# Sixteen modulation blocks of layer two placed in layer one's up projection

## The chip, the cores and the metric

The kernel runs on one core of a Trainium2 chip. The metric is the device time of one execution in microseconds (us). PE is the matmul engine, PEld its weight loads, DVE the vector engine, ACT the scalar engine, POOL the GpSimd engine, SP the engine that issues most DMAs. Every number is an fp32 number; a matmul on plain fp32 operands leaves two records on PE in the trace.

## The reference

Two trunk layers work on 384 tokens: 128 context tokens and 256 latent tokens, held side by side with two gap columns, 386 columns in all. For each layer `l` and each of the two condition vectors

```
m = silu(c) @ ada_w[l] + ada_b[l]            # 6 x 1024: sh1, sc1, g1, sh2, sc2, g2
h = rmsnorm(x, norm_mix_pre) * (1 + sc1) + sh1
z = h @ w_in                                 # mixer: RWKV-7, neighbourhood attention, retention
x = x + g1 * rmsnorm(merged @ w_out, norm_mix_post)
h2 = rmsnorm(x, norm_ffn_pre) * (1 + sc2) + sh2
u = dwconv3(h2 @ w_up);  val, gate = split(u)
x = x + g2 * rmsnorm((gelu(gate) * val) @ w_down, norm_ffn_post)
```

The modulation `m` depends on the condition vectors only, not on `x`. Its first third (sh1, sc1) is needed by the first norm of a layer.

## The kernel before, in words

Activations lie with channels on the partitions: eight tiles of 128 channels x 386 columns. All weights come as one stream of blocks of 128 x 1024 numbers (512 KB), 200 blocks a layer, through a ring of five slots. SP issues the loads in order (`sync`, L441 to L455): before it loads a block it waits until PE has read the block five places earlier. Block kinds in order: 16 first modulation blocks (`ADA0`), 2 shared ones, 4 pairs of heads with 18 each (10 dense, 8 late modulation), 36 of the merge, 8 of the output projection, 44 of the up projection (`UP0`), 22 of the down projection.

Dense blocks are "split": ACT copies the slot rounded into one of three buffers (`split`, L990), POOL writes the remainder back into the slot (`low`, L1740, two subtractions of 512 columns), and PE does three matmuls of 128x386 per 128x128 weight tile (`three`, L491), 24 for a block with eight tiles (`dense`, L499). ACT splits block j + 3 after it has taken block j's result. Modulation blocks are used as they are: the two silu'd condition vectors are the stationary operand, 128x2, and the block streams past it.

The first modulation (L576 to L588) takes 16 blocks, in two halves of eight. In each half, two matmuls of 512 columns a block, into two groups of output partitions, add up over the eight blocks. Between the blocks PE does the sums of squares of the norm (`sum_squares`, a matmul with a matrix of ones for each of eight squares that ACT makes, L1009): in layer one they follow blocks 4 to 11, in layer two blocks 8 to 15. Then ACT copies four rows (`mod_rows`, L1015), PE transposes them (`mod_turned`, L558), DVE adds the bias and makes `scale1` (L1459). The late modulation (`ada_late`, L563) does its blocks as four matmuls of 256 columns in four groups of output partitions.

At the boundary of the layers DVE makes the last reciprocal of layer one (`rstd_of(3)`), adds the residual in four pairs of tiles (`residual`, L1394); ACT squares each pair as it comes; PE sums; ACT takes the root; DVE the reciprocal (`rstd_of(0)`, L1420), then, in layer two, the modulation's scale, then the eight normed tiles, in turn with the remainders of the modulated ones (`normed_and_low`, L1467). ACT scales, shifts and rounds each (`modulate`, L979), with the splits of the first three dense blocks before and between. PE goes through the first three dense blocks together as the tiles come (`dense3`, L509), after some warming matmuls on constants (`keep_warm`, L548). The middle of a layer has the same sequence around the second norm, with no modulation blocks in it.

Each engine's instructions stand in the order in which this program writes them; semaphores carry what one engine waits for from another.

Of the kernel before, what the change touches and what calls it, by code (L numbers as in the profile page):

```python
# [23 lines left out]
ALU = mybir.AluOpType  # L24
# [3 lines left out]
P = 128  # L28
# [32 lines left out]
SPLIT_OF = {b: j for j, b in enumerate(SPLIT)}  # L61

# [19 lines left out]
NCN = 0  # L82
# [66 lines left out]
def trunk(nc, xin, wstream, prm_d, pk_d, cc_d, const_d, x_out, nak, nav, srw, srt):  # L149
    ctx = ExitStack()  # L150
    with ctx:
# [189 lines left out]
        with nc.Block() as block:  # L341
# [18 lines left out]
            def block_in(b):  # L360

                return w_loaded[b % RING].h, 16 * ((turn[0] * BLOCKS + b) // RING + 1)
# [69 lines left out]
            def _(sp):  # L432
# [3 lines left out]
                for layer in range(DEPTH):  # L436
                    turn[0] = layer
                    plain = 0
                    if layer == 0:
                        sp.dma_start(prm[:, :], prm_d[0]).then_inc(S["prm_in"].h, 16)  # L440
                    for b in range(BLOCKS):  # L441
                        old = b - RING
                        if layer == 0 and b == PAIR0:
                            sp.dma_start(const[:, 256:NCN], const_d[:, 256:NCN]).then_inc(S["const_in"].h, 16)
                        if layer == 0 and old < 0:
                            pass
                        elif old < 0 or old in SPLIT_OF:
                            sp.wait_ge(*read_up(SPLIT_OF[old] if old >= 0 else old))
                        else:
                            plain += 1  # L450
                            sp.wait_ge(*after("w_used", plain))
                        s_ = b % RING
                        sp.dma_start(ring[:, s_ * 1024:(s_ + 1) * 1024], wstream[layer, b]).then_inc(w_loaded[s_].h, 16)
                        if layer + 1 < DEPTH and old == DOWN0 + 4:
                            sp.dma_start(prm[:, :], prm_d[layer + 1]).then_inc(S["prm_in"].h, 16)  # L455
# [7 lines left out]
            def _(pe):  # L463
                pe.wait_ge(S["const_in"].h, 16)
                for layer in range(DEPTH):
# [25 lines left out]
                    def three(out, j, c, src, first, last, sig):  # L491

                        hi, lo = src
                        a, b = high(j)[:, c * P:(c + 1) * P], wlo[SPLIT[j] % RING][:, c * P:(c + 1) * P]
# [68 lines left out]
                    def ada_late(p, i):  # L563
# [5 lines left out]
                        if j == 0:  # L569
                            loaded(b)  # L570
                        mm(psz[32 * j:32 * j + 2, (ZP + ZPP * p + 19) % 2, 0:256], cs[:, k, :],
                           ring2[b % RING][:, j // 2, 256 * (j % 2):256 * (j % 2) + 256],
# [372 lines left out]
            def _(act):  # L945
                act.wait_ge(S["cleared"].h, 4)
                act.wait_ge(S["cc_in"].h, 16)
                for layer in range(DEPTH):
# [41 lines left out]
                    def split(j):  # L990
# [7 lines left out]
                        run(high(j), ring[:, b % RING * 1024:(b % RING + 1) * 1024], sig="w_hi")  # L998
# [16 lines left out]
                    def mod_rows():  # L1015
                        for j in range(4):
                            act.wait_ge(*after("row_done", j + 1))
# [12 lines left out]
                    mod_rows()  # L1030
# [284 lines left out]
                    for i in range(FT + 2):  # L1315
# [29 lines left out]
            def _(dve):  # L1345
# [4 lines left out]
                for layer in range(DEPTH):  # L1350
# [68 lines left out]
                    ts(omka, prm[:, PRM["k_a"]:PRM["k_a"] + 4], -1.0, 1.0, op1=ALU.add)  # L1419
                    rstd_of(0)  # L1420
# [26 lines left out]
                    def both(name):  # L1447
                        return prm[:, PRM[name]:PRM[name] + KT].unsqueeze(2).to_broadcast([P, KT, 2])

                    def mod_of(q):  # L1450

                        dve.wait_ge(*after("ada_done", q + 1))
                        for j in range(4):
                            m = 16 * q + 4 * j
                            tt(mod[:, m:m + 4], psw[:, 1 + q, :].rearrange("p (c r) -> p c r", c=4)[:, :, 32 * j:32 * j + 2],
                               prm[:, PRM["ada_b"] + m:PRM["ada_b"] + m + 4].unsqueeze(2).to_broadcast([P, 4, 2]), ALU.add)
                        L.settle()

                    mod_of(0)  # L1459
                    stt(scale1, mod[:, 8:16], 1.0, both("mix_pre"), op0=ALU.add, sig="mod_ready")  # L1460
# [267 lines left out]
            def _(pool):  # L1728
                for layer in range(DEPTH):
# [10 lines left out]
                    def low(j):  # L1740

                        pool.wait_ge(*after("w_hi", j + 1))
                        a = SPLIT[j] % RING
# [209 lines left out]
```

## Time and profile before

| | us |
|---|---|
| median of 3 runs | 2026.86 (2025.47 to 2027.21) |
| profiled execution, device time | 2030.75 |
| its span in the trace | 2028.6 |
| PE busy | 1905.9 |
| ACT busy | 939.8 |
| DVE busy | 1001.8 |
| POOL busy | 944.0 |
| moved by DMA | 231.52 MB |

The span runs from the first to the last instruction of the program; device time has what lies around it too. Times in the trace count from the span's start. Layer one ends and layer two begins at about 1012 us. A row of the timeline or of the chain merges neighbouring instructions of one kind: start, length, engine, line, what it writes and reads, how many. Nearly all instructions of an engine have the line of a helper (L471 for a matmul), so a row is told by the tiles it names: `ring,small` is a modulation matmul, `mix,const` a sum of squares, `hhi,whi`, `hlo,whi` and `hhi,ringlo` the three parts of a dense one.

### The profile page before, as it was taken

The page shows a single profiled execution, that of the slowest core. Times are in us where ns is not written, and L with a number is a line of the kernel's source. Part 1 is how long each engine was busy: PE and PEld are TensorE (multiplying, and loading weights), DVE is VectorE, ACT ScalarE, POOL GpSimd, SP SyncE. Part 2 cuts the span into 40 slices and gives each one's busy share as a digit, 9 for nine tenths or more (in the row PEclk, how much of TensorE's full clock was granted, in tenths as well). Part 3 has the DMA queues.
Part 4 walks back from the last instruction along what each step waited for, and adds up shares of the span by engine and source line. Part 5 has one row for each costly group of instructions (what it writes and reads, how often), then busy time and mean ns, then how long its engine had stood idle before and what let it go on. Part 6 is the DMA issues. An engine that isn't in the chain of part 4 may idle for free.

```text
span 2028.6 us, 41739 instructions
## 1 busy us (share of the span) xinstructions
PE 1905.9 (94%) x17940; PEld 1718.9 (85%) x17940; DVE 1001.8 (49%) x1516; ACT 939.8 (46%) x1766; POOL 944.0 (47%) x767
## 2 busy tenths in 40 slices
PE   6899999999999989999988999999999998999997
PEld 2887878797899879999947878787879997899996
DVE  2574747475611255552057657475745133555502
ACT  4554645454533454443345555364554334544432
POOL 1434426170666626666416153342516664466663
PEclk9999999999999989999989999999999999999998
DMA  7314232232443314434453141413224432244442
GB/s 291 101 50 143 64 117 94 89 115 86 135 124 122 120 63 124 124 122 127 123 204 124 50 140 55 136 65 125 87 88 156 125 125 83 94 125 125 125 125 73
DMA packets 65414, 231.52 MB, mean 114 GB/s; under 512 B 7376, under 2 KB 11856, under 8 KB 64592
## 3 DMA queue, kind: packets, MB, share of 16 engines
q1 hardware_dynamic: 59040, 215.21, 33.3%
q10 hardware_dynamic: 6192, 13.66, 1.9%
q8 instruction: 142, 2.33, 0.5%
q14 instruction: 40, 0.33, 0.0%
HBM read 223.58 MB, written 5.26 MB: 113 GB/s over the span
## 4 chain that ended last, share of the span: by engine, by line
PE 79%; DVE 9%; ACT 4%; issue 3%; POOL 2%; DMA 2%; ACTq 1%; SPq 0%; DVEq 0%; POOLq 0%
PE psz L471 57%; PE psw L471 20%; DVE work L1360 3%; ACT work L954 3%; DMA ring<-in_w 2%; POOL ringlo L1735 1%; DVE work L1369 1%; PE psz L479 1%; PE psw L479 1%; ACT whi L954 1%; DVE rstd L1369 1%; DVE part L1360 1%; DVE work L1363 1%; POOL work L1771 1%; DVE work L1366 0%
## 5 line engine op out<-in xcount | busy, mean ns | idle before, releaser
L1735 POOL TENSOR_TENSOR ringlo<-ring,whi 128x512 fp32r<-128x512 f32 x608 | 811.1, 1357 | 756.7 <-ACT whi L954 756.7
L471 PE MATMUL psz<-hhi,whi 128*128 128x386 f32 x1696 | 587.1, 346 | 23.2 <-POOL ringlo L1735 14.5
L471 PE MATMUL psz<-hlo,whi 128*128 128x386 f32 x1696 | 577.6, 341 | 0.0
L471 PE MATMUL psz<-hhi,ringlo 128*128 128x386 f32 x1696 | 576.4, 340 | 0.0
L954 ACT ACTIVATE whi<-ring 128x1024 fp32r<-128x1024 f32 x304 | 320.2, 1053 | 133.4 <-PE psz L471 125.1
L471 PE MATMUL psw<-work 64*64 64x64 f32 (+4 forms) x9024 | 348.8, 232 | 17.6 <-issue 9.1
L471 PEld LDWEIGHTS psw<-work 64*64 64x64 f32 (+2 forms) x9024 | 294.5, 137 | 73.1 <-issue 55.6
L471 PEld LDWEIGHTS psz<-hhi,whi 128*128 128x128 f32 x1696 | 321.0, 189 | 36.1 <-issue 18.9
L471 PE MATMUL psz<-part,whi 128*128 128x386 f32 x1344 | 346.6, 339 | 3.2 <-DVE work L1360 1.5
L471 PEld LDWEIGHTS psz<-hlo,whi 128*128 128x128 f32 x1696 | 322.9, 190 | 2.1
L471 PEld LDWEIGHTS psz<-hhi,ringlo 128*128 128x128 f32 x1696 | 321.0, 189 | 0.0
L471 PEld LDWEIGHTS psz<-part,whi 128*128 128x128 f32 x1344 | 245.2, 189 | 4.8 <-issue 2.8
L471 PE MATMUL psz<-part,ringlo 128*128 128x386 f32 x672 | 227.5, 339 | 0.0
L954 ACT ACTIVATE work<-psw 128x128 f32<-128x128 f32 (+6 forms) x320 | 121.1, 416 | 212.6 <-PE psw L471 180.0
L1360 DVE TENSOR_TENSOR mix<-mix 128x386 f32<-128x386 f32 x68 | 87.2, 1282 | 193.5 <-ACT mix L954 192.1
L1735 POOL TENSOR_TENSOR work<-work 128x386 f32<-128x386 f32 (+1 forms) x48 | 43.8, 919 | 277.9 <-ACT work L954 263.6
L954 ACT ACTIVATE work<-psz 128x386 f32<-128x386 f32 (+2 forms) x192 | 87.3, 473 | 183.4 <-PE psz L471 170.1
L1366 DVE SCALAR_TENSOR_TENSOR mix<-psz,prm,mix 128x385 f32<-128x385 f32 x168 | 104.1, 619 | 133.3 <-ACT mix L954 130.0
L954 ACT ACTIVATE mix<-psz,prm 128x386 f32<-128x386 f32 x84 | 49.1, 584 | 193.5 <-DVE mix L1360 100.7
L1360 DVE TENSOR_TENSOR work<-work 128x386 f32<-128x386 f32 (+2 forms) x184 | 130.3, 733 | 5.3 <-DVE work L1545 0.5
L471 PEld LDWEIGHTS psz<-part,ringlo 128*128 128x128 f32 x672 | 126.3, 188 | 0.0
L1360 DVE TENSOR_TENSOR work<-psz,work 128x386 f32<-128x386 f32 x48 | 26.8, 559 | 191.1 <-PE psz L471 190.1
(107 smaller groups left out, 1725.2 us busy)
## 6 DMA issues: line engine op xcount, KB each, us to landing
ring<-in_w SPq DMA_DIRECT2D x400, 512.0 KB, 3.5
pk<-in_pk ACTq DMA_DIRECT2D x8, 832.0 KB, 4.4
const<-in_const SPq DMA_DIRECT2D x1, 1795.0 KB, 10.0
work<-in_x SPq DMA_DIRECT2D x1, 1544.0 KB, 6.8
work<-in_x ACTq DMA_DIRECT2D x1, 1544.0 KB, 6.5
out_x<-work ACTq DMA_DIRECT2D x1, 1544.0 KB, 5.5
work<-out_x ACTq DMA_DIRECT2D x1, 1544.0 KB, 9.8
out_x<-work SPq DMA_DIRECT2D x4, 386.0 KB, 2.3
```

Of the source, the lines that this page charges most:

```text
L471: ins = nc.tensor.matmul(out, a, b, start=start, stop=stop, skip_group_check=True)
L479: ins = nc.tensor.transpose(out, a, ident)
L954: L.do(nc.scalar.activation(out, src, f, **kw), S[sig] if sig else None, free)
L1360: L.do(V.tensor_tensor(out, a, b, op), *sig_of(sig, free))
L1363: L.do(V.tensor_scalar(out, a, s1, s2, op0, op1), *sig_of(sig, None))
L1366: L.do(V.scalar_tensor_tensor(out, a, s_, b, op0, op1), *sig_of(sig, free))
L1369: L.do(V.reciprocal(out, a), *sig_of(sig, None))
L1735: L.do(G.tensor_tensor(out, a, b, op), S[sig] if sig else None)
L1771: L.do(G.tensor_scalar(kd, aa[d], par("k_a", p), omka[:, p:p + 1], ALU.mult, ALU.add), S["kd_ready"])
```

## The change

The order of the weight stream becomes a list, `ORDER`. Layer two's 16 first modulation blocks leave the head of its layer and stand in layer one's up projection, one behind each of the blocks 6, 8, ... 36 of its 44. Slots and load counts go by the place in that list. SP's loop runs over it with the same rule (the block five places earlier must have been read).

In both layers the first modulation's blocks are now four matmuls of 256 columns in four groups of output partitions, where they were two of 512 in two groups; the host packs the weights to match. In layer two PE transposes the rows and then does the eight sums of squares one behind the other, and 11 warming matmuls where there were 8. ACT copies layer two's four rows in layer one, between the up and the down projection. DVE makes layer two's `scale1` before it waits for the root of the first norm. In layer one DVE's order stays.

```diff
+AHEAD = {6 + 2 * n: ADA0 + n for n in range(2 * KT)}
+ORDER = [(0, _b) for _b in range(ADA0, SHARED0)]
+for _l in range(DEPTH):
+    for _b in range(SHARED0, BLOCKS):
+        ORDER.append((_l, _b))
+        if _l + 1 < DEPTH and _b - UP0 in AHEAD:
+            ORDER.append((_l + 1, AHEAD[_b - UP0]))
+PLACE = {lb: g for g, lb in enumerate(ORDER)}
...
+            def slot(b, on=0):
+                return PLACE[turn[0] + on, b] % RING
+            def block_in(b, on=0):
+                return w_loaded[slot(b, on)].h, 16 * (PLACE[turn[0] + on, b] // RING + 1)
...
+                for g, (layer, b) in enumerate(ORDER):
+                    if (layer, b) == (0, PAIR0):
+                        sp.dma_start(const[:, 256:NCN], const_d[:, 256:NCN]).then_inc(S["const_in"].h, 16)
+                    old = ORDER[g - RING] if g >= RING else None
+                    if old and old[1] in SPLIT_OF:
+                        turn[0] = old[0]
+                        sp.wait_ge(*read_up(SPLIT_OF[old[1]]))
+                    elif old:
+                        plain += 1
+                        sp.wait_ge(S["w_used"].h, plain)
+                    s_ = g % RING
+                    sp.dma_start(ring[:, s_ * 1024:(s_ + 1) * 1024], wstream[layer, b]).then_inc(w_loaded[s_].h, 16)
...
-                    pe.wait_ge(S["silu_c"].h, 1)
-                    for jp in range(2):
-                        for k in range(KT):
-                            b = ADA0 + KT * jp + k
-                            loaded(b)
-                            for i in range(2):
-                                j = 2 * jp + i
-                                mm(psw[32 * j:32 * j + 2, 1, :], cs[:, k, :], ring2[b % RING][:, i, :], k == 0,
-                                   k == KT - 1, "row_done" if k == KT - 1 else None)
-                            used[0] += 1
-                            i = b - ADA0 - (KT if layer else KT // 2)
-                            if 0 <= i < KT:
-                                sum_squares(0, (i,))
+                    def ada_first(b, on=0):
+                        jp, k = divmod(b - ADA0, KT)
+                        pe.wait_ge(*block_in(b, on))
+                        for j in range(4):
+                            mm(psw[32 * j:32 * j + 2, 1, 256 * jp:256 * jp + 256], cs[:, k, :],
+                               ring2[slot(b, on)][:, j // 2, 256 * (j % 2):256 * (j % 2) + 256], k == 0, k == KT - 1,
+                               "row_done" if (jp, k) == (1, KT - 1) else None)
+                        used[0] += 1
+                    if layer == 0:
+                        pe.wait_ge(S["silu_c"].h, 1)
+                        for b in range(ADA0, SHARED0):
+                            ada_first(b)
+                            if 0 <= b - ADA0 - KT // 2 < KT:
+                                sum_squares(0, (b - ADA0 - KT // 2,))
                     pe.wait_ge(*after("row_ready", 4))
                     mod_turned(0, modr[:, 0:512])
-                    keep_warm(8)
+                    if layer == 0:
+                        keep_warm(8)
+                    else:
+                        sum_squares(0)
+                        keep_warm(11)
...
                             dense(ZU + i, SU + i)
+                            if layer + 1 < DEPTH and i in AHEAD:
+                                ada_first(AHEAD[i], 1)
...
                     if layer == 0:
                         act.wait_ge(S["rows_clear"].h, 1)
-                    mod_rows()
+                        mod_rows()
...
+                    if layer + 1 < DEPTH:
+                        mod_rows(1)
                     d0 = SD
...
+                    if layer:
+                        first_mods()
                     rstd_of(0)
...
+                    if layer == 0:
+                        first_mods()
```

`first_mods` on DVE is the old `mod_of(0)` with the line that makes `scale1`; `mod_rows(on)` waits for the rows of the layer `on` ahead.

## Rows read from the trace of the kernel before

**Rows 1.** The page: busy time of the engines, shares of the chain, the split's group.

```profile
PE 1905.9 (94%) x17940; PEld 1718.9 (85%) x17940; DVE 1001.8 (49%) x1516; ACT 939.8 (46%) x1766; POOL 944.0 (47%) x767
...
PE 79%; DVE 9%; ACT 4%; issue 3%; POOL 2%; DMA 2%; ACTq 1%; SPq 0%; DVEq 0%; POOLq 0%
...
L954 ACT ACTIVATE whi<-ring 128x1024 fp32r<-128x1024 f32 x304 | 320.2, 1053 | 133.4 <-PE psz L471 125.1
```

**Rows 2.** Stretches: length, busy PE, PEld, DVE, ACT, POOL, granted clock, DMA share, GB/s.

```profile
10.00:35.00 25.00, 23.00 (x78) 4.47 (x80) 3.34 (x3) 7.68 (x15) 0.00 (x0) 1.00 0.88 316
...
752.00:918.00 166.00, 166.00 (x940) 166.00 (x939) 96.64 (x117) 75.93 (x117) 105.63 (x79) 1.00 0.40 124
1012.00:1039.00 27.00, 23.80 (x86) 4.86 (x84) 10.60 (x18) 9.14 (x18) 0.00 (x0) 1.00 0.81 288
```

**Rows 3.** The chain of waits at the boundary of the layers: start, length, what.

```profile
1038.75 0.35 ACT rstd L954
...
1044.11 3.58 DVE hbuf L1360 x3
...
1052.39 4.23 PE psw L471 x12
```

**Rows 4.** The timeline of DVE at the boundary: the two reciprocals.

```profile
1014.42 2.57 DVE L1369 RECIPROCAL rstd<-rstd 128x386 f32<-128x386 f32 x1 [11.91 <-ACT rstd L954]
...
1039.37 2.57 DVE L1369 RECIPROCAL rstd<-rstd 128x386 f32<-128x386 f32 x1 [14.18 <-ACT rstd L954]
```

**Rows 5.** The timelines of DVE and ACT in the middle of layer one.

```profile
708.06 2.57 DVE L1369 RECIPROCAL rstd<-rstd 128x386 f32<-128x386 f32 x1 [5.71 <-ACT rstd L954]
...
724.41 1.50 DVE L1360 TENSOR_TENSOR hbuf<-work,rstd 128x386 f32<-128x386 f32 x3
...
721.19 0.58 ACT L954 ACTIVATE rstd<-psw,small 128x386 f32<-128x386 f32 x1 [1.01 <-PE psw L471]
```

**Rows 6.** The timeline of POOL at the boundary.

```profile
1042.80 9.12 POOL L1735 TENSOR_TENSOR ringlo<-ring,whi 128x512 fp32r<-128x512 f32 x6 [39.15 <-ACT whi L954]
```

**Rows 7.** Stretches, as in rows 2: mid-layer sums, and the boundary's first dense matmuls.

```profile
710.00:717.00 7.00, 3.64 (x6) 1.83 (x7) 6.86 (x15) 1.99 (x4) 0.11 (x1) 0.51 0.00 0
...
1051.00:1058.00 7.00, 5.61 (x17) 5.61 (x18) 5.75 (x10) 6.40 (x14) 1.23 (x2) 0.53 0.00 0
```

**Rows 8.** The timeline of PE in the opening.

```profile
27.30 1.03 PE L471 MATMUL psw<-ring,small 128*2 128x512 f32 x4
...
29.10 1.03 PE L471 MATMUL psw<-ring,small 128*2 128x512 f32 x4
...
30.90 1.89 PE L471 MATMUL psw<-ring,small 128*2 128x512 f32 x8
```

**Rows 9.** The chain of waits in the opening.

```profile
34.34 10.10 DMA ring<-in_w
```

**Rows 10.** The timeline of PE in the first pair: late modulation matmuls.

```profile
158.88 1.04 PE L471 MATMUL psz<-ring,small 128*2 128x256 f32 x16
```

**Rows 11.** The timeline of PE: a dense block broken open for two other matmuls.

```profile
110.27 0.33 PE L471 MATMUL psz<-hhi,ringlo 128*128 128x386 f32 x1
110.53 0.49 PE L471 MATMUL psw<-pk,work 64*128 64x128 f32 x2
110.85 0.59 PE L471 MATMUL psw<-work 64*128 64x256 f32 x2
111.38 0.44 PE L471 MATMUL psz<-hhi,whi 128*128 128x386 f32 x1
```

**Rows 12.** DMA issues in the up projection: queue, count, size, median time to landing.

```profile
ring<-in_w SPq DMA_DIRECT2D x42, 512.0 KB, 3.5
```

**Rows 13.** The timelines of PE, POOL and ACT: down projection's start, and row copies.

```profile
918.76 0.52 PE L471 MATMUL psz<-part,whi 128*128 128x386 f32 x2
...
927.21 5.06 POOL L1735 TENSOR_TENSOR ringlo<-ring,whi 128x512 fp32r<-128x512 f32 x4 [3.77 <-ACT whi L954]
...
1039.23 2.41 ACT L954 ACTIVATE work<-psw 2x512 f32<-2x512 f32 x4
```

More of the change, by code:

```diff
@@ L435, in _ @@
                 sp.dma_start(const[:, 0:256], const_d[:, 0:256]).then_inc(S["const_in"].h, 16)
[L436 to L455, printed above, removed]
+                sp.dma_start(prm[:, :], prm_d[0]).then_inc(S["prm_in"].h, 16)
+                plain = 0
+                for g, (layer, b) in enumerate(ORDER):
[10 more added lines that the diff above has]
+                    sp.dma_start(ring[:, s_ * 1024:(s_ + 1) * 1024], wstream[layer, b]).then_inc(w_loaded[s_].h, 16)
+                    if old and old[0] + 1 < DEPTH and old[1] == DOWN0 + 4:
+                        sp.dma_start(prm[:, :], prm_d[old[0] + 1]).then_inc(S["prm_in"].h, 16)
+                turn[0] = DEPTH - 1
                 for i in range(KT // 2):
@@ L493, in three @@
                         hi, lo = src
-                        a, b = high(j)[:, c * P:(c + 1) * P], wlo[SPLIT[j] % RING][:, c * P:(c + 1) * P]
+                        a, b = high(j)[:, c * P:(c + 1) * P], wlo[slot(SPLIT[j])][:, c * P:(c + 1) * P]
                         mm(out, a, hi, first, False)
@@ L997, in split @@
                             act.wait_ge(*read_up(j - 3))
-                        run(high(j), ring[:, b % RING * 1024:(b % RING + 1) * 1024], sig="w_hi")
+                        run(high(j), ring[:, slot(b) * 1024:(slot(b) + 1) * 1024], sig="w_hi")
                     if layer == 0:
@@ L1013, in _, with mod_rows @@
                     root(0)
-                    def mod_rows():
+                    def mod_rows(on=0):
                         for j in range(4):
-                            act.wait_ge(*after("row_done", j + 1))
+                            act.wait_ge(*after("row_done", EACH["row_done"] * on + j + 1))
                             r = slice(32 * j, 32 * j + 2)
@@ L1419, in _, with both, mod_of, first_mods @@
                     ts(omka, prm[:, PRM["k_a"]:PRM["k_a"] + 4], -1.0, 1.0, op1=ALU.add)
+                    def both(name):
+                        return prm[:, PRM[name]:PRM[name] + KT].unsqueeze(2).to_broadcast([P, KT, 2])
+                    def mod_of(q):
+                        dve.wait_ge(*after("ada_done", q + 1))
+                        for j in range(4):
+                            m = 16 * q + 4 * j
+                            tt(mod[:, m:m + 4], psw[:, 1 + q, :].rearrange("p (c r) -> p c r", c=4)[:, :, 32 * j:32 * j + 2],
+                               prm[:, PRM["ada_b"] + m:PRM["ada_b"] + m + 4].unsqueeze(2).to_broadcast([P, 4, 2]), ALU.add)
+                        L.settle()
+                    def first_mods():
+                        mod_of(0)
+                        stt(scale1, mod[:, 8:16], 1.0, both("mix_pre"), op0=ALU.add, sig="mod_ready")
+                    if layer:
+                        first_mods()
                     rstd_of(0)
@@ L1445, in decay_logs @@
                         dve.wait_ge(S["const_in"].h, 32)
[L1447 to L1460, printed above, removed]
+                    if layer == 0:
+                        first_mods()
                     def lo_of(parts, raw, sig, hi_sig, n):
@@ L1742, in low @@
                         pool.wait_ge(*after("w_hi", j + 1))
-                        a = SPLIT[j] % RING
+                        a = slot(SPLIT[j])
                         for i in range(2):
@@ L1803, in _ @@
                         low(j)
-        assert ZL % 2 == 0 and BLOCKS % RING == 0
+        assert ZL % 2 == 0
         for name, n in EACH.items():
@@ L1887 @@
         late = ada[:, :, 1:].reshape(8, P, 2, 4, 2, 256).transpose(2, 4, 0, 1, 3, 5).reshape(32, P, 1024)
-        seq = [ada[:, :, 0].transpose(2, 0, 1, 3, 4).reshape(16, P, 1024), wi[12:14]]
+        seq = [ada[:, :, 0].reshape(8, P, 4, 2, 256).transpose(3, 0, 1, 2, 4).reshape(16, P, 1024), wi[12:14]]
         for p in range(PAIRS):
```

4 lines of the change are left out of this document (1 added, 3 removed).

## The prediction

> **What bounds the kernel now.** I read the page's busy shares first, then its chain of waits, then the stretches by stage. PE is busy for 94% of the span and makes up 79% of the chain [rows 1]: nearly everywhere time is what PE takes, and an instruction added to PE is paid in full. The stage table shows where that is strictly so and where not. In the first layer's up projection (752 to 918) PE is busy for 166.00 of 166 us at full clock with the DMA engines at 0.40. Two stretches differ: the opening, where the DMA engines are at 0.88, and the boundary of the layers, 1012 to 1039, where PE is shown busy for 23.80 of 27 us, but with the second layer's modulation blocks between the sums of squares [rows 2]. So I went to the boundary's chain in order of time: the root of the first norm starts at 1038.75, the normed rows at 1044.11, and dense matmuls run without a gap only from 1052.39 [rows 3]. The change moves PE work from a stretch where it lengthens a chain into one where PE is the bound.
>
> **The change part by part.** Each time is taken from the profiled execution, span 2028.6, 2030.75 with what lies around it; that is 3.9 above the median 2026.86. The difference is worked out on the first and taken off the second.
>
> *Boundary, the blocks that leave.* DVE starts the last reciprocal of layer 0 at 1014.42 [rows 4] and the root of the next norm starts at 1038.75: 24.3 us. The middle of a layer has the same sequence with no modulation blocks (reciprocal, four residual pairs, eight squares, eight sums, root): reciprocal at 708.06, root at 721.19, 13.1 us [rows 5]. With the blocks gone the boundary's sequence is this one; PE's transposes of the rows come while DVE is at the residual, and the new sums and 11 warming matmuls are the same as there. Gain 11.2. What is late next is the last residual pair, then two squares and sums.
>
> *Boundary, scale ahead of the reciprocal.* The reciprocal starts at 1039.37 and takes 2.57, to 1041.94 [rows 4]; the first normed row starts at 1044.11 in the chain [rows 3]. Between lie four row copies on ACT, the transposes on PE and the scale on DVE, which afterwards all lie before the root. Gain 2.2. ACT's two weight splits then also start earlier, and with them POOL.
>
> *Boundary, what shares the rest.* POOL's six subtractions took 9.12 there [rows 6], and DVE's three normed rows 3.58 [rows 3] against 1.50 in mid-layer, where POOL does nothing [rows 5]. POOL will start about 1.7 after the root (root and first split on ACT), where it started 4.1 after, so it clears out some 0.5 sooner relative to the first dense matmul. Then the clock: PE ran at 0.53 granted from 1051 to 1058, the lower level of 1.2 GHz, after gaps in its work; in mid-layer it did so from 710 to 717, where only sums stood [rows 7]. After the change PE still waits between the warming matmuls and the first normed rows, some 4 us where it was 2, so it will be at the lower level again, perhaps from sooner and so for less of the dense work. 5.6 us at half speed cost 2.8; it may go or double, bounds -2.9 and +2.9. With POOL's half microsecond I take a gain of 0.8. Boundary together: 11.2 + 2.2 + 0.8 = 14.2, bounds 11 to 17.
>
> *The blocks in the up projection.* Sixteen times, four matmuls of 256 columns in four column groups between two dense blocks. Two blocks of the old form (2 groups of 512) take 1.89 with their tail, eight records that start 0.43 apart in pairs [rows 8], so 512 columns in half the array's groups cost 0.86, and 256 in four groups 0.43 if all four run side by side. They do: the late modulation already issues this shape, 16 records (two blocks) in 1.04 [rows 10]. Changing over costs more. In the opening two blocks with a sum between them start at 27.30 and 29.10 [rows 8]: 1.80 for 0.86 + 0.64 of streaming (386 columns in proportion), so 0.30 for going to a whole-array matmul and back. And where a layer's dense matmuls are broken open today for two matmuls of 128 and 256 columns (0.64 together), the last dense one starts at 110.27, its successor would at 110.45, and it does at 111.38 [rows 11]: 0.93, so 0.29 above the streaming. I take 0.43 + 0.29 = 0.72 a block, 16 x 0.72 = 11.5 lost. Bounds: 0.52 a block (the late form, half of 1.04), 8.3; and 0.43 with twice 0.29, 16.2.
>
> A rule of the Trainium skill speaks here, "TensorEngine Tiling (Array Packing)": in Tiling Modes it says that changing the tiling mode, as against the tile, drains the engine, though its table of theoretical speedups gives up to fourfold for a dimension of 32 or less. By the speedup alone the sixteen blocks would cost 6.9 and the whole come out 4.6 lower than mine; the 0.29 and 0.30 of the rows side with the drain, and nothing of the sum hangs on the page.
>
> *The ring.* Each moved block takes one of five slots, so every other up block is now loaded when the up block three ahead of it in use ends, not earlier. From that end PE still has two dense blocks (24 matmuls at 166.00/940 = 0.177, 4.25 each [rows 2]) and two modulation blocks before it needs the weights: 9.9. Landing takes 3.5 in this stage [rows 12], then ACT's split 1.05 [rows 1] and POOL's two subtractions 2.5 [rows 13]: 7.1 with a little for the signals. ACT stands in the split some 3 us, but the instruction behind it, the next centre tap, waits for PE until later anyway. Cost nothing while landing stays below about 6; beyond that each microsecond is paid fifteen times. SP issues sixteen loads in this stage that it issued later before, in 166 us at 0.40: hidden.
>
> *Row copies before the down projection.* ACT makes the four copies (2.41 for four at the boundary [rows 13]) ahead of the split of the fourth down block. POOL's pair for that block ended at 927.21 + 2.5 = 929.7; the down projection began at 918.76 [rows 13] and wants the block after 24 units of 0.53, at 931.5. Cover 1.8, so 0.6 is lost; bounds 0 and 2.4.
>
> *The opening.* The chain there goes through the load of the third split weight block, queued behind the large constants and landing 10.10 after its issue at 34.34 [rows 9]; both are issued when the thirteenth and fourteenth modulation blocks have been read. Between the first sum that paces it and that point stand seven blocks, each 0.43 shorter: 3.0 at most by PE. The DMA engines are at 0.88 over these 25 us [rows 2], so 3.0 is idle there too; they cannot give more. I take 2.8, bounds 0 (transfers set the pace after all) and 3.4. Two further row copies behind the last block stand beside the wait for the third split block, which ends at 44.44: cover for them is some 5 us.
>
> Sum: -14.2 + 11.5 + 0.6 - 2.8 = -4.9. Profiled 2030.75 to 2025.9; median 2026.86 to 2022.0.
>
> **Rivals.** *Cheap blocks.* The block costs what the late form shows, 0.52: the sum is -8.1, 2018.8. For it: weights of two columns load in a moment and the array is filled by others. Against it: the two changeover rows agree at 0.29 to 0.30.
>
> *Less is gained than moved.* The opening is set by transfers (0), and the boundary gives only 12.5, because PE is at 1.2 GHz for longer after its wait: -12.5 + 11.5 + 0.6 = -0.4, 2026.5. For it: DMA at 0.88, and two gaps that grow. Against it: mid-layer shows the same sequence at 13.1 with its own cold stretch in it.
>
> *Slower: a starved ring.* One mechanism: the up block behind a modulation block lands later than 6 us after its issue, so POOL's half is late and PE waits once for every two up blocks. It decides from 6.0 on; at 6.9, 0.9 x 15 = 13.5 is lost and the time is 2035.5. Against it is the 3.5 of [rows 12]; for it, that loads now come in pairs, and ACT, which makes the splits, also carries the taps.
>
> *It doesn't do what it says:* the four groups take turns. 1.7 a block instead of 0.43 is 20 more, 2042; [rows 10] all but excludes it.
>
> **How the numbers follow.** Forecast 0.50, own range 2019 to 2025; cheap blocks 0.20; less gained 0.20; starved ring 0.09; taking turns 0.01. About 0.2%, 4.05 us, is what a measurement of this kernel can tell from none. Faster, below 2022.8: 0.32 of the forecast, all of the cheap blocks and little of the third, 0.53. Slower, above 2030.9: 0.10. Same 0.37. The range that leaves out two in ten: 2015.5 to 2029.
>
> **What would show it.** After the change the reciprocal-to-root time at the boundary should be 13.1 and the first normed row should follow the reciprocal at once; 16 groups of eight two-column matmuls should stand in the up projection, each moving the dense matmul behind it by 0.72 (0.52 or 1.0 shows my price wrong); PE should wait for POOL there not once; the third split block of the opening should land near 41.6. PE waits on POOL or ACT in the up projection, or a boundary above 16, would make it wrong.

## The result, and the profile after

The changed kernel takes 2013.85 us (2011.04 to 2016.47, 6 runs) against 2026.32 (2023.49 to 2029.09, 6 runs) of the kernel before on the same chip: ratio 0.9938, interval 0.9925 to 0.9951. Over all later comparisons the kernel before has a median of 2024.46 (81 runs), the kernel after one of 2013.39 (11 runs, these six among them): 11.1 us. The forecast was a gain of 4.9, from 2026.86; 2.4 of the miss is that first median of three, which stands above that of the 81. The other 6.2 are the subject here.

In the profiled execution (2013.39, span 2011.4) the page shows PE a little less of the chain [rows 1]:

```profile
PE 1894.6 (94%) x18074; PEld 1714.3 (85%) x18074; DVE 1012.3 (50%) x1516; ACT 941.8 (47%) x1766; POOL 939.0 (47%) x767
...
PE 77%; DVE 11%; ACT 5%; POOL 3%; issue 2%; DMA 1%; ACTq 1%; SPq 0%; DVEq 0%; POOLq 0%
```

The stretches, columns as in [rows 2] and [rows 7]: in the up projection PE stays busy without a gap and the DMA share has gone from 0.40 to 0.49; the boundary's dense matmuls have 0.76 of the clock where they had 0.53.

```profile
760.00:918.00 158.00, 158.00 (x952) 147.59 (x951) 94.36 (x104) 67.95 (x103) 94.37 (x70) 1.00 0.49 164
...
1040.00:1047.00 7.00, 6.04 (x25) 5.53 (x26) 6.37 (x11) 6.08 (x15) 2.10 (x3) 0.76 0.00 0
```

The boundary in DVE's timeline: the two reciprocals of [rows 4] are 14.23 apart where they were 24.95, and the normed rows follow the second at once (in [rows 3] they stood 2.17 behind its end). In the chain, dense matmuls run without a gap from 1042.73 (1052.39 before).

```profile
1017.86 2.57 DVE L1391 RECIPROCAL rstd<-rstd 128x386 f32<-128x386 f32 x1 [11.92 <-ACT rstd L974]
...
1032.09 2.57 DVE L1391 RECIPROCAL rstd<-rstd 128x386 f32<-128x386 f32 x1 [2.97 <-ACT rstd L974]
1034.69 4.40 DVE L1382 TENSOR_TENSOR hbuf<-work,rstd 128x386 f32<-128x386 f32 x3
...
1054.14 1.27 DVE L1388 SCALAR_TENSOR_TENSOR work<-psw,prm,work 128x385 f32<-128x385 f32 x2 [4.01 <-ACT work L974]
```

One block in the up projection, in PE's timeline: without it the next dense matmul would start at 779.94 (they follow at 0.18), with it at 780.57, so 0.63 a block ([rows 11] gave 0.72).

```profile
779.76 0.34 PE L482 MATMUL psz<-hhi,ringlo 128*128 128x386 f32 x1
780.03 0.61 PE L482 MATMUL psw<-ring,small 128*2 128x256 f32 x8
780.57 0.45 PE L482 MATMUL psz<-hhi,whi 128*128 128x386 f32 x1
```

The waits of 735 to 925 (what waited, for what: us in total, times, longest): the split waits for its weights, as foreseen, and PE waits for POOL once only, not fifteen times.

```profile
ACT whi L974 <- DMA ring<-in_w: 27.5, 16, 2.5
...
PE psz L482 <- POOL ringlo L1764: 2.1, 1, 2.1
```

The opening in PE's timeline ([rows 8]): a block takes 0.61 at full clock, and PE now waits for landings that come 1.28 apart. POOL's first half block behind the three dense blocks starts 3.1 earlier (below).

```profile
11.10 1.03 PE L482 MATMUL psw<-ring,small 128*2 128x256 f32 x8 [0.16 <-DMA ring<-in_w]
12.38 1.03 PE L482 MATMUL psw<-ring,small 128*2 128x256 f32 x8 [0.25 <-DMA ring<-in_w]
...
17.45 0.61 PE L482 MATMUL psw<-ring,small 128*2 128x256 f32 x8
...
29.58 0.61 PE L482 MATMUL psw<-ring,small 128*2 128x256 f32 x8 [1.93 <-DMA ring<-in_w]
```

The load of the third split block, in the chain, now ends at 42.59 (44.44 before), 1.85 earlier; the prediction had 41.6. The rest of the 3.1 comes behind it: from 45 to 55 the granted clock is 0.83 where it was 0.51.

```profile
33.16 9.42 DMA ring<-in_w
```

**Where the 17.2 us between the two profiled spans lie.** Up projection, from the mid-layer root [rows 5] (713.32 after) to the down projection's first matmul [rows 13] (921.29 after): 197.57 to 207.97, +10.4. Down, to the first reciprocal: +0.9. Boundary, from there to the first tap on DVE (1065.53 before, 1054.14 after): 51.11 to 36.28, -14.8. Opening: -3.1. These are the terms of the sum, together -6.6. What it had no term for are the pairs of both layers. POOL's rows at the start and the end of layer one's four pairs, before and then after:

```profile
62.90 3.75 POOL L1735 TENSOR_TENSOR ringlo<-ring,whi 128x512 fp32r<-128x512 f32 x3 [14.56 <-ACT whi L954]
...
510.83 2.49 POOL L1735 TENSOR_TENSOR ringlo<-ring,whi 128x512 fp32r<-128x512 f32 x2 [23.09 <-ACT whi L954]
```

```profile
59.80 3.77 POOL L1764 TENSOR_TENSOR ringlo<-ring,whi 128x512 fp32r<-128x512 f32 x3 [13.31 <-ACT whi L974]
...
502.59 2.49 POOL L1764 TENSOR_TENSOR ringlo<-ring,whi 128x512 fp32r<-128x512 f32 x2 [22.98 <-ACT whi L974]
```

447.9 to 442.8: -5.1, in work that is the same on both sides. Layer two's, from the first tap to 1512.26 and 1495.43: 446.7 to 441.3, -5.4. The remaining stages differ by under 1 us each. The profiled execution before is 6.3 above the median of the 81, so these differences are on the large side. The second profiles of the two kernels (from the experiments below, spans 13.2 apart) give, in the same order, +11.9, +0.9, -13.8 and -2.1, and for the pairs -5.1 and -5.5.

The waits of PE show what is new in the pairs. "Issue" is a wait that no semaphore ends; before, then after:

```profile
PE psw L471 <- issue: 9.5, 8, 2.2
```

```profile
PE psw L482 <- issue: 3.5, 5, 1.2
...
PE psz L482 <- issue: 0.3, 1, 0.3
```

They lie in the densest runs of small matmuls (40 records in 0.86 us below). In PE's timeline of layer one's second pair, before:

```profile
274.22 0.86 PE L471 MATMUL psw<-work 64*64 64x64 f32 x40
277.30 0.48 PE L471 MATMUL psw<-work 64*64 64x64 f32 x6 [2.22 <-issue]
277.72 1.03 PE L471 MATMUL psz<-ring,small 128*2 128x256 f32 x8
```

and after:

```profile
266.55 2.31 PE L482 MATMUL psw<-work 64*64 64x64 f32 x139
269.70 0.34 PE L482 MATMUL psw<-work 64*64 64x64 f32 x5 [0.84 <-issue]
```

Before, those over 0.8 us stand at PE's matmul records 1481, 2994 and 4507, counted from the start, and in layer two at 10421 and 11934; after, at 2995, 6149 and 10551. The opening has 64 records more by then, so 2994 and 2995 are different places of the pair. The page has a queue for code, in packets of 16 KB, 142 of them for 17,940 matmul records: one for 126.

```profile
q8 instruction: 142, 2.33, 0.5%
```

None of them starts between 267.5 and 274.7, and one does between 274.7 and 275.8, when PE stands still; it ends at 275.76, and PE goes on at 277.30:

```profile
DMA packets 24, 0.07 MB, mean 67 GB/s; under 512 B 9, under 2 KB 9, under 8 KB 23
...
q8 instruction: 1, 0.02, 5.3%
```

This holds throughout: in seventeen profiles of this case there are 93 such waits over 0.4 us behind PE's first matmul, and every one ends 1.24 to 1.61 us (median 1.42) after the end of a code packet, though packets come 3 us apart or more there. So PE waits for its own code: ahead of the five waits over 2 us it has gone through 212 to 222 records since the end of the packet before, where a packet holds about 126. The Trainium skill, "Runtime: NRT & Kernel Launch", Instruction fetch mechanics, says that the sequencer fetches 16 KiB blocks of 256 instructions by its own queue and that crossing a boundary is "mostly hidden". The packets agree; the waits, up to 2.2 us each, are its unhidden part.

### The profile page after: what moved, and what is told of

Same layout as the page of the kernel before. It is cut to its first block, busy times and chain, and to the rows that moved or that the text cites. A ratio compares the mean times of both kernels' runs of the same rounds, so it can differ in the third digit from the quotient of the medians.

```text
span 2011.4 us, 42003 instructions
## 1 busy us (share of the span) xinstructions
PE 1894.6 (94%) x18074; PEld 1714.3 (85%) x18074; DVE 1012.3 (50%) x1516; ACT 941.8 (47%) x1766; POOL 939.0 (47%) x767
## 4 chain that ended last, share of the span: by engine, by line
PE 77%; DVE 11%; ACT 5%; POOL 3%; issue 2%; DMA 1%; ACTq 1%; SPq 0%; DVEq 0%; POOLq 0%
PE psz L482 55%; PE psw L482 20%; DVE work L1382 4%; ACT work L974 3%; POOL ringlo L1764 2%; DVE work L1391 2%; DMA ring<-in_w 1%; DVE part L1382 1%; ACT whi L974 1%; PE psz L490 1%; DVE rstd L1391 1%; PE psw L490 1%; DVE work L1385 1%; POOL work L1800 1%; DVE work L1388 0%
## 5 line engine op out<-in xcount | busy, mean ns | idle before, releaser
L1382 DVE TENSOR_TENSOR work<-work 128x386 f32<-128x386 f32 (+2 forms) x184 | 135.9, 763 | 5.3 <-DVE work L1574 0.5
```

Of the source, the lines that this page charges most:

```text
L1382: L.do(V.tensor_tensor(out, a, b, op), *sig_of(sig, free))
```

## The experiments

**The kernel after again.** 

> The changed kernel once more, for a second profile. Between the two profiles shown the opening gave 3.1 us, the up projection cost 10.4 and the boundary gave 14.8, which with the 0.9 of the down projection is 6.6 us faster; the other 11 us of the 17.2 lie in the stages of the four pairs (5.8 in layer one, 5.7 in layer two), which the change does not touch. Theory A: the pairs' stages differ by chance, in where PE's lower clock falls; then this profile has other times there than the first of the same kernel, by some us, and the ratio stays near 0.994 to 0.997. Theory B: the pairs run shorter because of the change; then both stages keep their times within 1 us of the first profile of the changed kernel, and the ratio is 0.994.

 Measured: 2012.35 (2011.13 to 2015.15), 0.9944 [0.9927, 0.9960]. Layer one's pairs, by POOL's rows as above, 441.5, layer two's 442.4, waits without a semaphore 3.9: within 1.3 us of the first profile, so not chance of the size in question.

**What the blocks cost.**

```diff
-                        for j in range(4):
+                        for j in range(4 if not on or k == KT - 1 else 0):
...
```

> Leaves out the matmuls of 14 of the 16 modulation blocks in the up projection (the last of each half stays, and the blocks are still loaded and waited for), so layer two's first scale and shift lack most of their sum. My price of 0.72 a block: 10.1 us faster than the changed kernel. The price in the trace of the changed kernel (the up projection longer by 10.4 for 16): 9.1. Cheap blocks (0.52): 7.3. If part of the 10.4 is the ring (ACT waits there for loads, 27 us in 16 waits) the gain is less than the streaming and changeover together, and waits of PE remain in the up projection.

 Measured: 2001.58 (1999.77 to 2003.27), 0.9887 [0.9869, 0.9905]: 11.8 below the kernel after, 10.8 below its repeat. The stage from the mid-layer root to the down projection is 10.4 shorter (197.52 for 207.97), 0.75 for each of the 14 blocks. The price of a block was right.

**The old opening.**

```diff
-                        for j in range(4):
+                        if not on:
+                            for i in range(2):
+                                j = 2 * jp + i
+                                mm(psw[32 * j:32 * j + 2, 1, :], cs[:, k, :], ring2[slot(b)][:, i, :], ...
+                        for j in range(4 if on else 0):
...
```

> The changed kernel with layer one's modulation blocks in their old form (two matmuls of 512 columns in two groups); all else as changed. My term: 2.8 us slower than the changed kernel, with the third split block of the opening landing 3 us later. Theory B in the form that the shorter opening puts layer one's pairs into a better phase: some 6 us more than that, and the pairs' stage of layer one as long as in the kernel before. Transfers set the opening: no difference.

 Measured: 2020.97 (2016.92 to 2025.53, 12 runs), 0.9984 [0.9972, 0.9997]: 7.6 above the kernel after, where the opening has a term of 2.8. Its profile has the start of the pairs at 62.04, 2.2 and 3.0 us later than the two of the kernel after, and 447.4 in layer one's pairs with waits for code at 1481, 2994 and 4507, as in the kernel before; layer two's pairs keep 442.3. This is where the missing gain was found: it comes with the opening, and not inside it.

**The scale late.**

```diff
-                    if layer:
-                        first_mods()
-                    rstd_of(0)
+                    rstd_of(0)
+                    if layer:
+                        first_mods()
```

> The changed kernel with layer two's scale made on DVE after the reciprocal again (the row copies and transposes stay ahead). My term of 2.2 us was for copies, transposes and scale together; the scale alone is five small operations of DVE: 0.6 to 0.8 us slower at the boundary, from reciprocal to first normed row. Rival: none, since POOL keeps DVE from its first normed rows anyway: 0.

 Measured: 2013.01 (2009.62 to 2021.61), 0.9948 [0.9928, 0.9968]: no difference to the kernel after, though 0.7 us is less than these times can tell. In its profile the first normed row comes 4.06 after the root (3.22 in the kernel after), later by 0.84 as expected; but from the last reciprocal of layer one to the first tap it takes 35.89 (36.28), so nothing is left of that at the end of the boundary.

**The place of the code, first try.** The kernel before again, for chance, and then 128 instructions at the head of PE's stream, before and with the old opening:

```diff
             def _(pe):
+                for _ in range(128):
+                    pe.wait_ge(S["cleared"].h, 4)
                 pe.wait_ge(S["const_in"].h, 16)
```

> The kernel before once more, with a profile. It asks how much of the pairs' time in one profile is chance. If the pairs' waits that no semaphore ends belong to places in TensorE's instruction stream, they stand at the same counts of matmul records as in the first profile (1481, 2994, 4507 in layer one), with about 9 us of them in all, and layer one's four pairs take about 448 us again. If they were chance, they stand elsewhere. For layer two's pairs (445.8 us in the first profile, 440 to 444 in the kernels after) I expect 441 to 446. Time: 2024.

 Measured: 2024.65 (2022.00 to 2030.64), 1.0001 [0.9989, 1.0013]. Waits at 1481, 2994 and 4507 again, 7.9 us in all, layer one's pairs 446.5: places, not chance. Layer two's pairs took 447.9 (446.7 in the first profile), not less as expected.

> The kernel before with 128 instructions more at the head of TensorE's stream, each a wait for something that has come. They do no work; they shift every later instruction of TensorE by about as many places as layer one's opening in four groups does. Theory of places (TensorE waits where its code arrives in pieces, and the price depends on where in a pair that falls): the waits without a semaphore in layer one's pairs move to other places and shrink from 9.5 us to about 4, the pairs take about 442 us for 448, and the time is 2018, some 6 us under the kernel before. Rival (the opening itself, its earlier end or the state of the clock after it, sets the pairs' time): the pairs stay at 448 and the time at 2024, or a little more for the 128 instructions at the start, which cost 1 to 6 us if nothing covers them.

 Measured: 2026.67, 1.0013 [1.0002, 1.0023]. 

> The kernel after with layer one's opening in its old form (2021 us without the addition), and the same 128 waits at the head of TensorE's stream. Theory of places: layer one's pairs take about 442 us for 447.5, and the time is about 2015: only the opening's own 2 to 3 us are left between it and the kernel after. Rival (the opening itself): no change, 2021, pairs at 447.5.

 Measured: 2026.15, 1.0008 [0.9998, 1.0018]. Neither came faster. The waits for code did move, but to 1449 and 2962, by 32 records and not 64: the trace has only 64 instructions more for 128 written. They shrank (9.5 to 5.5, 10.2 to 7.5), layer one's pairs took 445.0 and 442.3, and the addition itself held PE's first matmul back from about 10 to 12.8. A half-done test with a cost of its own settles nothing about the time.

**256 waits at the same place**, for an earlier event, so that the shift is half a packet, old opening and kernel after. 

> The kernel after with layer one's opening in its old form, and 256 waits for an early event at the very head of TensorE's stream, ahead of its first real wait, where TensorE has nothing to do until the first weights land at 9.8 us. In the run before, 128 such waits moved TensorE's code by only 64 instructions (a quarter of a 16 KB packet, 32 matmul records), so 256 of them should move it by the half packet that the four groups of the opening add. Theory of places: the waits without a semaphore in layer one's pairs fall from 8 to 9 us over both layers to about 4, layer one's pairs take about 442 us for 447.5, and the time is about 2015. Rival (the opening's form itself, by the clock or by an earlier end, sets the pairs' time): pairs 447 and 2021.

 Measured: 2021.30, 0.9982 [0.9971, 0.9993]; waits for code 4.5 behind the first matmul, layer one's pairs 443.2: the waits are those of the theory, the time is the rival's. 

> The kernel after with the same 256 waits at the head: this moves its code by another half packet, back to the phase that the kernel before has. Theory of places: layer one's pairs go from 442 to about 448 us, the waits without a semaphore from about 4 to 8 or 9 us, and the time from 2013 to about 2019. Rival (the opening itself): pairs 442 and 2013.

 Measured: 2019.02, 0.9977 [0.9966, 0.9989]; waits for code 10.1, at 1546, 3059 and 4572, layer one's pairs 443.5, where the theory had 448. The waits went both ways as the theory has it, the pairs' time only in part. But PE's first matmul now came at 14.8, and the pairs began 2.4 and 2.2 us later than without the waits; net of that the times moved by -2.1 and +3.4, not by 6.

**The same without a delay at the head:** small matmuls behind layer one's keep-warm matmuls, 32 for half a packet, 64 for a whole one, 32 with the old opening.

```diff
                         keep_warm(8)
+                        for _ in range(32):
+                            mm(w(3, 0, 64)[0:64], const[0:64, 0:64], const[0:64, 0:64])
```

> The kernel after with 32 small 64x64 matmuls more behind layer one's keep-warm matmuls, where TensorE then waits 2.2 us for VectorE's first low part: half a packet of code (64 matmul records), in a place that can hide most of their 1.3 to 1.5 us. Theory of places: the waits without a semaphore go from about 4 us to 9 or 10 (at the counts of pad_after: 1546, 3059, 4572), and the time goes up by 3 to 5 us, to 2016 to 2018. Rival (the 256 waits at the head of pad_after cost all of its 6 us): 2013 to 2014.

 Measured: 2016.90 (2014.61 to 2024.03), 0.9969 [0.9953, 0.9985]. Waits without a semaphore:

```profile
PE psw L482 <- issue: 6.5, 4, 2.2
...
PE psz L482 <- issue: 2.9, 2, 1.8
```

> The control: 64 such matmuls, a whole packet of code, so that the packets' ends fall on the same places of the pairs as in the kernel after. Theory of places: waits without a semaphore about 4 us, and 2013 to 2015, that is less than with 32, though twice the work is added (2.7 us, of which 2.2 lie beside the wait). Rival (the added matmuls themselves cost): more than with 32.

 Measured: 2016.32 (2012.19 to 2021.82), 0.9955 [0.9938, 0.9972]:

```profile
PE psw L482 <- issue: 3.6, 4, 1.3
...
PE psz L482 <- issue: 0.4, 1, 0.4
```

> The kernel after with layer one's opening in its old form, and 32 small matmuls at the same place (its wait behind them is 4.1 us): the phase of the kernel after. Theory of places: waits without a semaphore fall from 10 to about 4 us, and the time from 2021 to 2016 to 2018; what is then left to the kernel after is the opening's own 3 us. Rival: 2021.

 Measured: 2016.42 (2012.40 to 2017.22), 0.9951 [0.9936, 0.9966], 4.6 under the old opening, whose rows come first:

```profile
PE psw L482 <- issue: 8.6, 6, 2.0
...
PE psz L482 <- issue: 1.6, 1, 1.6
```

```profile
PE psw L482 <- issue: 3.8, 5, 1.2
...
PE psz L482 <- issue: 0.2, 1, 0.2
```

The control missed its 2013 to 2015, and the added matmuls were not hidden: in PE's timeline their records, all into one tile, follow at 58 ns (7.5 us for the 64, 3.7 for the 32), and the dense matmuls behind them begin at 50.67 and 47.54, against 42.83 in the kernel after. So the times of the two alone do not exclude the rival that the matmuls themselves cost. With the old opening they do: there 32 more matmuls make the kernel faster.

Half a packet more brings the kernel after the waits of the kernel before, a whole packet takes them away again, and half a packet takes them from the old opening. The same place of the pair as before, with 32 small matmuls added:

```profile
269.21 0.86 PE L482 MATMUL psw<-work 64*64 64x64 f32 x41
272.28 0.34 PE L482 MATMUL psw<-work 64*64 64x64 f32 x5 [2.21 <-issue]
272.55 0.61 PE L482 MATMUL psz<-ring,small 128*2 128x256 f32 x8
```

and with 64:

```profile
267.78 1.96 PE L482 MATMUL psw<-work 64*64 64x64 f32 x118
271.07 0.34 PE L482 MATMUL psw<-work 64*64 64x64 f32 x5 [1.32 <-issue]
```

In time: 64 start the pairs 3.1 later than 32 do (63.29 against 60.17), and take 0.6 less, so the place is worth 3.7 there. Four pairs of kernels give 2.1, 3.4, 3.7 and 4.6. Each has an uncertainty of 3 to 4 by its intervals; all have the sign. The first three also rest on starts of single profiles, and in the seven profiles with the new opening and nothing added these lie anywhere between 57.2 and 60.3; the 4.6 needs none, and its two intervals do not meet. I take 3.5, an estimate: less than the 6 us by which the waits differ. In the profiles the place shows in layer one's pairs alone: 440.0 with 64 small matmuls against 442.7 with 32, and 443.5 against 447.4 with the old opening; layer two's take 442.4 against 441.9, and 442.4 against 442.3.

**The groups without the move.** Both layers' blocks in four groups, layer two's left at its head:

```diff
-AHEAD = {6 + 2 * n: ADA0 + n for n in range(2 * KT)}
+AHEAD = {}
...
+    if _l:
+        ORDER += [(_l, _b) for _b in range(ADA0, SHARED0)]
...
```

> The kernel before with both layers' first modulation blocks in four column groups, but layer two's left at its head: nothing is moved, the scale is made where it was. By my sum the move is worth 14.2 at the boundary against 11.5 + 0.6 in layer one: 2.1 us. So with the opening's 3 us and the pairs' 5 to 6 us kept, and the 16 blocks at the head of layer two cheaper by 0 to 3 us, this takes 2013 to 2016, 0 to 3 us more than the kernel after. Rival (the move carries the gain): 2020 or more.

 Measured: 2014.97 (2013.13 to 2016.84), 0.9954 [0.9941, 0.9966]: 1.6 above the kernel after, and the two intervals overlap. The move, which gave the change its name, is the small part. In the stages that it touches the profiles show next to nothing: 12.2 less at the boundary against 11.3 more from the mid-layer root to it.

**Some blocks left at the boundary.** Five at layer two's head:

```diff
-AHEAD = {6 + 2 * n: ADA0 + n for n in range(2 * KT)}
+LATE = 5
+AHEAD = {6 + 2 * n: ADA0 + n for n in range(2 * KT - LATE)}
...
```

> The kernel after with 11 of the 16 blocks between layer one's up-projection blocks, and 5 left at the head of layer two's stream, where TensorE waits for the residual and the norm, their weights already in the ring. If the wait there covers them, the up projection loses 5 x 0.65 = 3.2 us and nothing comes back at the boundary: 2009 to 2010. Rival: the last blocks stand on the path after all (their rows are joined later, before the norm's scale): 5 x 0.7 us come back and some of the join too, 2012 to 2016. The shift of the later code, a few hundred instructions against the kernel after, can move layer two's pairs by 2 to 5 us either way by the theory of places.

 Measured: 2009.94 (2008.55 to 2010.70), 0.9932 [0.9920, 0.9944]. Then eight, with the row copies between the last squares:

> The kernel after with 8 of the 16 blocks left at the head of layer two, five in the ring when the residual ends and three that land while the squares are made, and the copies of the rows between the last squares instead of ahead of them. In the run with 5 left, the up projection lost 4.6 us with its 5 blocks and the boundary gave back 2.6, of which 1.0 were the rows' copies ahead of the first square and the rest the blocks' own place. Expected: up projection 8 x 0.65 to 0.9 = 5 to 7 us shorter than in the kernel after, boundary 0 to 3 us longer, 2007 to 2010. Rival (the late loads delay the next weights or the rows): 2011 to 2014.

 Measured: 2006.93 (2004.37 to 2012.34), 0.9918 [0.9903, 0.9932]: 6.5 under the kernel after, the fastest here. From the mid-layer root to the last reciprocal of layer one it takes 5.4 less than the kernel after, and would take 6.9 less but for a stretch at the lower clock (last section). The boundary gives back 3.8; its reciprocals are 17.64 apart:

```profile
1007.64 2.57 DVE L1400 RECIPROCAL rstd<-rstd 128x386 f32<-128x386 f32 x1 [11.92 <-ACT rstd L983]
...
1025.28 2.57 DVE L1400 RECIPROCAL rstd<-rstd 128x386 f32<-128x386 f32 x1 [1.32 <-ACT rstd L983]
```

So of the 6.4 between the two profiled spans (2005.0 and 2011.4) only 1.6, or 3.1 at the same clock, lie in the stages that the edit touches (1.8 and 3.3 with five blocks left). The rest lies in stages that it does not touch: 1.5 in the opening, 2.6 in layer one's pairs. Its waits for code are the smallest of all, 3.2 us.

That blocks can stay at the boundary for little goes with a part of the chain before that the prediction does not name: 10.2 of the 24.3 us between reciprocal and root were loads of modulation blocks, not PE's work on them.

```profile
1018.18 5.19 DMA ring<-in_w
...
1024.56 5.03 DMA ring<-in_w
```

## Why the prediction was wrong

*The blocks that leave* (11.2). Reciprocal to root went from 24.3 to 13.6: 10.7. Right, and the late next was the last residual pair, as said. What left was a wait for loads more than PE's work (rows above), which the sum did not need to know.

*Scale ahead of the reciprocal* (2.2). Root to first normed row is 2.1 shorter. With the scale late it is still 1.2 shorter, by the rows' copies and transposes, which the move takes away; the 0.84 of the order on DVE is gone again by the first tap. The size was right, but the scale's share bought nothing.

*What shares the rest* (0.8). From the first normed row to the first tap 2.0 are gained: the clock came back sooner, 0.76 against 0.53. Boundary in all 14.8 for 14.2.

*The blocks in the up projection* (11.5). 0.63 at a single block, 0.75 a block by leaving them out: right. The 10.4 of the first pair of profiles is 1.5 too low, since the kernel before has a stretch at the lower clock in that stage and the kernel after none; the second profiles, at full clock both, give 11.9, again 0.75 a block. *The ring* (0): PE waited for POOL once. *Row copies* (0.6): 0.9.

*The opening* (2.8). 3.1 in the profile; 3.0 by times at the same place of the code (2016.42 against 2013.39). The size was right, by luck: PE does wait for landings there (up to 1.93), and the third split block lands only 1.85 earlier in the first pair of profiles and 0.23 later in the second (43.09 and 43.32). The rest is the clock behind it, from 45 to 55: 0.51 to 0.83, and 0.66 to 1.00.

*The step that failed* is one that the sum passes over: that every stage the change does not touch keeps its time. The opening in four groups doubles its matmuls, so all of PE's code behind it moves by half a packet, and in the pairs, where PE runs through code fastest, its waits for code fall from 8 to 10 us to about 4. That they move with the place, either way, is shown; that it is worth about 3.5 us in time is shown in sign, by the old opening with and without 32 small matmuls above all, and less well in size. No term, no rival and no bound of the range had it, though "issue 3%" stood in the chain that was read [rows 1].

*What stays open.* Of 11.1, by times, the opening makes 3.0, the place 3.5 and the move 1.6; by the stages of the groups without the move, cheaper blocks at the boundary make some 1.4. About 1.6 is left, within the uncertainty. The stages are less well explained.

In layer one's pairs the place is not all: with the waits of the kernel before but the new opening (32 small matmuls, and the 256 waits) they take 442.7 and 443.5, not 447. Some of this is the clock. Behind the same wait PE stands at the lower of its two levels (1.2 GHz) in the kernel before, and at full clock with 32 small matmuls; the old opening's 447.4 has no such stretch there, and is not explained by it:

```profile
277.00:283.00 6.00, 5.70 (x50) 3.16 (x49) 1.58 (x5) 0.00 (x0) 0.00 (x0) 0.50 0.40 113
```

```profile
272.30:278.30 6.00, 6.00 (x79) 3.77 (x82) 1.87 (x6) 1.30 (x6) 0.00 (x0) 1.00 0.50 171
```

Layer two's pairs, from the first tap, take 446.7 to 448.2 in three profiles of kernels whose blocks stand at its head (444.6 in the fourth, with 128 waits), 440.7 to 445.5 in all that move blocks away; the place does not explain these. The waits for code stand at the same records there without the move as with it (10550 and 10551), but last 1.74 against 0.89 (1.42 in the second profile of the kernel after), and PE then falls to the lower level in the one case and not in the other; first without the move, then the kernel after:

```profile
1154.00:1158.00 4.00, 3.77 (x50) 1.91 (x50) 1.57 (x5) 0.00 (x0) 0.00 (x0) 0.57 0.39 111
```

```profile
1155.00:1159.00 4.00, 4.00 (x67) 2.48 (x68) 1.58 (x5) 0.00 (x0) 0.00 (x0) 1.00 0.67 224
```

Why the same place waits longer was not tried; the profiled execution without the move (2016.84) is also 1.9 above its median. My baseline was thin too: a median of three, 2.4 above that of 81.

## What to carry to other kernels

Before pricing an edit that adds or removes many instructions on an engine that is never idle, look for its waits that no semaphore ends and for the code queue's packets beside them: the edit moves all the code behind it, and a stage that it does not touch can gain or lose some microseconds. Test such a gain with a control that moves the code and does nothing else, half a packet and a whole one, and see what the control itself costs (the 64 small matmuls took 7.5 us here). And move only as much work out of a wait as the wait can't hold: five to eight of sixteen blocks fitted there, and in the stages that they touch leaving them gained some 3 us at the same clock, where the move as a whole gained next to nothing in its own.

## What the runs showed of the hardware

PE's code lands in 16 KB packets of about 126 matmul records; it goes on 1.24 to 1.61 us after the end of the packet it waits for, and waits up to 2.2 us. Waits for one event, written 128 times, took 64 instructions in the trace; written 256 times they still held PE's first matmul back by 5 us. The added 64x64 matmuls, all into one tile, left a record every 58 ns; those of the pairs left one every 17 to 21 ns (139 in 2.31 us, 40 in 0.86 us).

A stage whose code is the same has two times: 6 us near the start of the up projection stand at 0.72 of the clock in one kernel (32 small matmuls, 209.50 from the mid-layer root to the down projection) and at 1.00 in another (after, 207.97). Eight of the seventeen profiles have such a stretch, and the first one of the kernel before is among them. 1.5 us is thus no finding in one profile.

```profile
734.00:740.00 6.00, 5.60 (x23) 5.60 (x24) 0.93 (x2) 0.72 (x1) 5.33 (x5) 0.72 0.32 114
```

```profile
733.00:739.00 6.00, 3.90 (x23) 3.88 (x23) 2.47 (x4) 2.44 (x3) 6.00 (x6) 1.00 0.61 229
```
